# Retrieval compares in bfloat16, six more row dots during the retrieval, and a new order of the last gate stores and tile loads in a two-layer decoder trunk

### Which function is being tuned?

```python
def peer(h, wq, subkeys, u_tab, v_tab):
    """PEER: 8 heads of product-key retrieval over N_KEYS^2 single-neuron experts."""
    def chunk_fn(hc):                                   # 128 positions
        q = (hc @ wq).reshape(t, PEER_HEADS, 2, D_KEY_HALF)
        s = jnp.einsum("thpk,pnk->thpn", q, sk)
        s1, i1 = lax.top_k(s[:, :, 0], PEER_TOPK)       # 16 of 128 keys, twice
        s2, i2 = lax.top_k(s[:, :, 1], PEER_TOPK)
        cand = (s1[..., :, None] + s2[..., None, :]).reshape(t, PEER_HEADS, PEER_TOPK * PEER_TOPK)
        best, j = lax.top_k(cand, PEER_TOPK)
        e = (jnp.take_along_axis(i1, j // PEER_TOPK, axis=-1) * N_KEYS
             + jnp.take_along_axis(i2, j % PEER_TOPK, axis=-1))
        gate = jax.nn.softmax(best, axis=-1)
        act = jax.nn.gelu(jnp.einsum("thkd,td->thk", u_tab[e], hc), approximate=False)
        return jnp.einsum("thk,thkd->td", gate * act, v_tab[e])
```

### What was edited?

Four edits. The compare that finds, for each rank, which of the 50 (or 20) candidates was picked, reads and writes bfloat16 in place of float32, with the ranks innermost; the product with the codes still writes float32, and the sum over candidates reads it with the ranks at a stride. The number of dots amid the retrieval (`EARLY`) goes from 34 to 40 per layer, and the tiles after which GpSimd issues the gathers are listed anew. The eight pieces of the last half of gates are stored two at a time behind tiles 116 to 119, not all ahead of tile 116. SyncE issues the loads of all four last `u` tiles ahead of its wait for the stored gates, where two of them stood behind that wait and behind the first loads of products and gates.

```diff
@@ -86,7 +86,7 @@
-STOPS = ((0, 3, 3, 2, 0, 2), (2, 2, 2, 2, 2, 2), (2, 2, 2, 2, 2, 2))
+STOPS = ((0, 3, 3, 3, 2, 2), (2, 2, 2, 3, 2, 2), (3, 2, 2, 3, 2, 2))
 EARLY = sum(sum(s) for s in STOPS)
 GROUP_TILE = TB * TILES_PER_BLOCK + RING
 BESIDE = 6
@@ -98,8 +98,8 @@
-FETCH_AFTER = (13, 14, 15, 16, 17, 18, 19, 20, 21, 23, 24, 25, 26, 27, 29, 30, 33, 34, 36, 37, 39, 40, 42, 43, 44, 45,
-               47, 48, 50, 51, 54, 55, 57, 58, 59, 60, 62, 63, 64, 65, 66, 67, 68, 69, 70, 71)
+FETCH_AFTER = (13, 14, 15, 16, 17, 18, 19, 20, 21, 22, 23, 24, 25, 26, 27, 28, 29, 31, 32, 34, 35, 37, 38, 39, 40, 41,
+               42, 43, 45, 46, 48, 49, 51, 52, 53, 55, 56, 57, 58, 59, 60, 61, 62, 63, 64, 65, 67, 68, 69, 70, 71, 71)
 assert len(FETCH_AFTER) == EARLY + BESIDE + U_RING
 GROUP_LOWS = range(GROUP_TILE + 4, GROUP_TILE + 1 + GROUPS)
@@ -186,7 +186,7 @@
         cand, code = (cand_both[:, i, :].rearrange("p (a b) -> p a b", b=NCAND) for i in range(2))
         best_v = topk_part(HEADS, TOPK)
         best_i = topk_part(HEADS, TOPK).bitcast(U32)
-        best_f = topk_part(HEADS, TOPK)
+        best_b = sb("best_b", [P, HEADS, TOPK], BF16)
         best_e = topk_part(HEADS, TOPK)
         cand2 = oh_c.rearrange("p a b c -> p (a b c)").bitcast(F32)[:, 0:HEADS * NCAND].rearrange(
             "p (a b) -> p a b", a=HEADS)
@@ -208,7 +208,7 @@
         iota_i = sb("iota_i", [P, P], I32)
         iota_2 = sb("iota_2", [P, P, 2], BF16)
         ident_r = sb("ident_r", [P, P], F32R)
-        iota_f = sb("iota_f", [P, P])
+        iota_r = sb("iota_r", [P, NCAND, HALF_K], BF16)
         var_c = sb("var_c", [P, 2 * TB])
         root_c = sb("root_c", [P, 2 * TB])
         root_t = sb("root_t", [P, 2 * TB])
@@ -247,7 +247,8 @@
         q = part(0, Q_TILES, T)
         work2 = part(2048, 2 * HEADS, NK)
         work2_0 = u_more[:].rearrange("p a (b c) -> p (a b) c", c=NK)
-        pick = [part(4096, HEADS, HALF_K, NFIRST), part(4096 + HEADS * HALF_K * NFIRST, HEADS // 2, HALF_K, NCAND)]
+        pick = [part(4096, HEADS, NFIRST, HALF_K), part(4096 + HEADS * HALF_K * NFIRST, HEADS // 2, NCAND, HALF_K)]
+        pick_oh = part(0, HEADS // 2 * NCAND * HALF_K // 2).bitcast(BF16)
         scores = part(8192, TB, 2 * HEADS, NK)
         gate_st = part(0, 2, NK, HALF)
         g_ring = part(0, RING // 2, DT // HALF, 2 * HALF)
@@ -392,15 +393,13 @@
                         sp.dma_start(g_ring[:, s // 2, :, :], gate_dram[:, :, bass.ds(j4 * (RING // 2) + s // 2, 1), :]
                                      .rearrange("b p o t -> p b (o t)")).then_inc(g_ld[s // 2], 16)
-                for s in range(2):
+                for s in range(RING):
                     load(first - 1, s)
                 for r in range(2):
                     sp.wait_ge(g_st[r], GATE_STORED * ((l + 1) * DB + 1))
                 for s in range(RING):
                     sp.wait_ge(act_st[s], 16 * (l * EXPERT_TILES // RING + 1))
                     load_products(0, s)
-                for s in range(2, RING):
-                    load(first - 1, s)
                 for s in range(RING):
                     load(first, s)
@@ -658,10 +657,12 @@
                             nc.scalar.copy(gate_st[:, half, :, g * GROUP + 4 * w:g * GROUP + 4 * w + 4]
                                            .rearrange("p j t -> p t j"),
                                            ps[2 + w][:].rearrange("p (t j) -> p t j", t=4)).then_inc(S["g_ev"], 1)
-                for piece in range(GATE_PIECES):
-                    store_gates(2 * DB - 1, piece)
                 for j in range(GROUP_TILE + GROUPS, EXPERT_TILES - 1):
                     expert_step(j)
+
+                    at = 2 * (j - GROUP_TILE - GROUPS)
+                    for piece in range(at, min(at + 2, GATE_PIECES)):
+                        store_gates(2 * DB - 1, piece)
                 def prod_hi(grp, s, head=False):
                     grp, s = grp + s // RING, s % RING
@@ -955,7 +956,7 @@
                         ins = V.max_index(best_i[:, h, 8:16], best_v[:, h, 8:16], cand2[:, h, :])
                     then_top(ins)
-                    chained(V.tensor_copy(best_f[:], best_i[:]))
+                    chained(V.tensor_copy(best_b[:], best_i[:]))
                     chained(V.tensor_copy(gate_z[:], best_v[:, :, 0:1].rearrange("p h o -> p (h o)")))
                     V.tensor_tensor(best_v[:], best_v[:], gate_z[:].unsqueeze(2).to_broadcast([P, HEADS, TOPK]),
                                     ALU.subtract).then_inc(S["exp_in"], 1)
@@ -966,15 +967,17 @@
                     def picked(heads, ranks, n, done):
                         nh, nr = heads.stop - heads.start, ranks.stop - ranks.start
+                        at_rank = pick_oh[:, 0:nh * n * nr].rearrange("p (h n r) -> p h n r", h=nh, r=nr)
                         t = pick[n == NCAND][:, 0:nh, :, :]
-                        V.tensor_tensor(t, best_f[:, heads, ranks].unsqueeze(3).to_broadcast([P, nh, nr, n]),
-                                        iota_f[:, 0:n].unsqueeze(1).unsqueeze(1).to_broadcast([P, nh, nr, n]),
+                        V.tensor_tensor(at_rank, best_b[:, heads, ranks].unsqueeze(2).to_broadcast([P, nh, n, nr]),
+                                        iota_r[:, 0:n, :].unsqueeze(1).to_broadcast([P, nh, n, nr]),
                                         ALU.is_equal).then_inc(S["topk"], 1)
                         dve.wait_ge(S["topk"], b * PICK_STEPS + (l * TB * PICK_STEPS + done + 1))
-                        V.tensor_tensor(t, t, code[:, heads, 0:n].unsqueeze(2).to_broadcast([P, nh, nr, n]),
+                        V.tensor_tensor(t, at_rank, code[:, heads, 0:n].unsqueeze(3).to_broadcast([P, nh, n, nr]),
                                         ALU.mult).then_inc(S["topk"], 1)
                         dve.wait_ge(S["topk"], b * PICK_STEPS + (l * TB * PICK_STEPS + done + 2))
-                        V.tensor_reduce(best_e[:, heads, ranks], t, AX_X, ALU.add).then_inc(S["topk"], 1)
+                        V.tensor_reduce(best_e[:, heads, ranks], t.rearrange("p h n r -> p h r n"), AX_X, ALU.add
+                                        ).then_inc(S["topk"], 1)
                         dve.wait_ge(S["topk"], b * PICK_STEPS + (l * TB * PICK_STEPS + done + 3))
                     PICK_STEPS = 9
@@ -1162,7 +1165,7 @@
             dve.wait_ge(S["consts"], 1)
             V.tensor_copy(iota_2[:], iota_i[:].unsqueeze(2).to_broadcast([P, P, 2]))
-            V.tensor_copy(iota_f[:], iota_i[:])
+            V.tensor_copy(iota_r[:], iota_i[:, 0:NCAND].unsqueeze(2).to_broadcast([P, NCAND, HALF_K]))
             dve.wait_ge(S["inputs"], 16 * N_INPUTS)
             dve.wait_ge(S["c_ready"], 1)
             for i in range(KC):
```

### What does the profiler show before the change?

The page is one execution under the profiler, slowest core; times in us unless marked ns, Lnnn a source line. Parts: engine busy times, 40 slices in busy tenths (PEclk is TensorE's granted clock), DMA queues, the critical chain, the costliest instruction groups (busy, mean ns, idle before and its releaser), DMA issues.

```text
span 3029.7 us, 47977 instructions
## 1 busy us (share of the span) xinstructions
PE 2879.3 (95%) x15754; PEld 2552.0 (84%) x15754; DVE 2397.0 (79%) x4326; ACT 1209.4 (40%) x1590; POOL 1242.3 (41%) x788
## 2 busy tenths in 40 slices
PE   4978999999998999999989799999999979999998
PEld 3756899999998788888878589999999968888886
DVE  6965699999994788888855317998999758888887
ACT  2433343446662333333332334333566523333333
POOL 2623478873336222222134334888532452222221
PEclk8989999999999999999999999999999989999999
DMA  6335677789999999999934224878899999999995
GB/s 248 139 121 198 223 240 260 256 282 326 335 347 374 352 354 353 350 357 352 351 132 173 77 73 147 272 260 263 297 340 349 343 356 360 354 352 354 354 352 205
DMA packets 364590, 850.71 MB, mean 281 GB/s; under 512 B 31392, under 2 KB 195360, under 8 KB 363808
## 3 DMA queue, kind: packets, MB, share of 16 engines
q1 hardware_dynamic: 239888, 479.53, 46.4%
q0 software_dynamic: 73728, 268.47, 24.5%
q10 hardware_dynamic: 50832, 100.84, 8.7%
HBM read 741.76 MB, written 106.95 MB: 280 GB/s over the span
## 4 chain that ended last, share of the span: by engine, by line
PE 76%; DVE 15%; DMA 4%; issue 2%; ACT 1%; SPq 0%; POOL 0%; ACTq 0%; another core or an unknown queue 0%; DVEq 0%; POOLq 0%
PE bank L1454 11%; PE bank L1456 11%; PE bank L1455 11%; PE bank L1404 8%; PE bank L1406 8%; PE bank L1405 8%; PE bank L1425 4%; PE bank L1304 4%; PE bank L1306 4%; PE bank L1305 4%; DVE rows L1204 3%; DMA w_raw<-stream 1%; DMA act_dram<-act_words 1%; DVE shared L970 1%; DVE shared L974 1%
## 5 line engine op out<-in xcount | busy, mean ns | idle before, releaser
L550 ACT ACTIVATE w_hi<-w_raw 128x1024 fp32r<-128x1024 f32 x342 | 361.9, 1059 | 674.7 <-PE bank L1456 660.3
L1454 PE MATMUL bank<-w_hi,h_hi 128*128 128x512 f32 x1536 | 600.1, 391 | 13.1 <-DVE w_lo L1083 5.9
L1456 PE MATMUL bank<-w_lo,h_hi 128*128 128x512 f32 x1536 | 599.3, 390 | 0.0
L1455 PE MATMUL bank<-w_hi,h_lo 128*128 128x512 f32 x1536 | 599.2, 390 | 0.0
L492 POOL DMA_INDIRECT shared<-stream,v_idx x256 | 254.3, 993 | 765.1 <-DVE rows L1120 729.3
L1404 PE MATMUL bank<-h_hi,w_hi 128*128 128x384 f32 x1376 | 467.0, 339 | 4.9 <-ACT act_words L628 4.9
L1406 PE MATMUL bank<-h_lo,w_hi 128*128 128x384 f32 x1376 | 461.4, 335 | 0.0
L1405 PE MATMUL bank<-h_hi,w_lo 128*128 128x384 f32 x1376 | 461.3, 335 | 0.0
L1083 DVE TENSOR_TENSOR w_lo<-w_raw,w_hi 128x1024 fp32r<-128x1024 f32 x256 | 313.6, 1225 | 177.3 <-ACT w_hi L550 176.5
L1454 PEld LDWEIGHTS bank<-w_hi,h_hi 128*128 128x128 f32 x1536 | 289.5, 188 | 75.1 <-issue 15.4
L1455 PEld LDWEIGHTS bank<-w_hi,h_lo 128*128 128x128 f32 x1536 | 289.6, 189 | 60.2
(11 more groups left out here) (203 smaller groups left out, 5328.5 us busy)
## 6 DMA issues: line engine op xcount, KB each, us to landing
w_raw<-stream SPq DMA_DIRECT2D x600, 512.0 KB
act_dram<-act_words ACTq DMA_DIRECT2D x256, 192.0 KB
gate_dram<-shared ACTq DMA_DIRECT2D x96, 512.0 KB
shared<-act_dram SPq DMA_DIRECT2D x256, 192.0 KB
shared<-gate_dram SPq DMA_DIRECT2D x128, 384.0 KB
oh_j<-mod_rows SPq DMA_DIRECT2D x60, 512.0 KB, 5.2
oh_ic<-mod_rows SPq DMA_DIRECT2D x20, 512.0 KB, 5.5
shared<-mod_rows SPq DMA_DIRECT2D x16, 512.0 KB, 14.0
```

The source lines that it names most:

```text
L550: nc.scalar.activation(hi_of(grp, s), w_raw[:, s, :], ACT.Copy).then_inc(S["hi_ready"], 1)
L1454: MM(o, p_hi, hi, start=start, stop=False)
L1455: MM(o, p_lo, hi, start=False, stop=False)
L1456: ins = MM(o, p_hi, lo, start=False, stop=stop)
```

### How fast was the old version?

| | us |
|---|---|
| time before, median of 3 runs (lowest to highest) | 3031.65 (3031.23 to 3032.82) |
| the profiled execution: time, span | 3031.38, 3029.7 |
| TensorE matmul busy | 2879.3 (95%) |
| VectorE busy | 2397.0 (79%) |
| GpSimd busy | 1242.3 (41%) |
| ScalarE busy | 1209.4 (40%) |
| mean DMA rate over the span | 281 GB/s |

### What was expected?

The prediction took the end of each layer's u phase to be bound by DMA: 8.4 us from the dots plus 0.5 to 1 from the orders, about 9 per layer, 18 in all, giving 3013.5 us, between 3004 and 3024.

### Faster or slower?

Run time stayed within half a per cent, down by 0.48%.

| | us |
|---|---|
| time after, median of 6 runs (lowest to highest) | 3016.71 (3014.43 to 3017.65) |
| time before, beside it, median of 6 runs | 3031.44 (3028.22 to 3032.82) |
| ratio after to before, 95% interval | 0.9952 [0.9941, 0.9962] |
| profiled execution after: span | 3015.9 |

A forecast was written before the change was run, and what follows sets the result against it.

The forecast's parts named there:

- The six dots are worth 8.4 us per layer: End of each u phase: six dots fewer take 6 x 0.524 MB off, at 373 GB/s 8.4 us per layer.
- The last dot is what releases the v phase: End of layer 0's u phase: the last event that releases the v phase is the last dot, at 985.7 us.
- The new orders of stores and loads are worth 0.5 to 1 us more per layer, from gathers that GpSimd no longer issues late: End of each u phase: stepped stores and earlier loads remove two TensorE waits, mostly in the dots' shadow; 0.5 to 1 us.
- The bfloat16 compare pays for the dots: Retrieval, VectorE: six dots cost 7.3 us per layer; the compare, from 2.87 to about 1.0 us, covers that.
- by up to 20 us per layer: Retrieval, VectorE: twelve compares in bfloat16 give back up to 20 us.
- What is left over is slack, not time: Retrieval: TensorE hardly waits for it now, so VectorE time left after paying for the dots shortens nothing.
- the forecast of 18 us, 9 in each tail: End of each u phase: dots at 8.4 us plus orders at 0.5 to 1, about 9 us per layer, 18 in all.
- The retrieval late by some 12 us, from the strided sum and the crowded gathers: Rival, retrieval: TensorE waits some 12 us per layer for first gates, time about 3038 us; chance of slower 0.05.

### Why was the prediction right, and which of its steps were wrong?

**The main cause.** The kernel went from 3031.44 to 3016.71 us because six gathers of 0.5 MB per layer, and their dots, moved out of a stretch that is bound by DMA into the retrieval, where the DMA engines have room (a share of 0.72 and 239 GB/s before, between 343 and 640 us of layer 0, and 0.75 and 252 GB/s after), and because the bfloat16 compare made room for the dots on VectorE, above all in layer 0. With only the dots put back the kernel took 3032.46 us, as long as before (ratio 1.0003 [0.9993, 1.0013]). With only the compare put back to float32 it took 3040.04 us, no shorter than before (1.0018 [1.0007, 1.003]; four of its ten runs lie at 3028 to 3032 us, six at 3039 to 3043). With compare and dots but both old orders it took 3013.55 us (0.9944 [0.9927, 0.9962]), so those two parts carry all of the gain. The dots without the compare and without the new orders were not run.

**The six dots are worth 8.4 us per layer: right in size, with the new orders in place.** Putting them back lengthened the tail, the time from a layer's last copy of gates to its first v matmul, by 7.9 us in layer 0 (67.2 to 75.1) and by 8.1 us in layer 1. The estimate was the gathers' bytes over the rate of the stretch, 3.1 MB at 373 GB/s. Without the new orders they are worth less there, 5.0 and 6.5 us (71.7 to 66.7 and 72.7 to 66.2, compare alone against compare and dots); the whole time then fell by 0.43% (0.9987 to 0.9944), about 13 us.

**The last dot is what releases the v phase: true before, wrong after.** In the kernel before, the last dot ended at 985.7 us and the first v matmul started at 988.4. In the changed kernel the last dot ends at 961.9 us and the first v matmul starts at 980.6. What it waits for is the first v tile, whose load SyncE issued only at 958.95, behind its wait for the stored gates (over at 954.0), and which landed 18 us later. That the 8 us came true all the same is because the stretch is bound by bytes and not by the one transfer that ends last: with the dots put back there were 10 us in which no engine worked and the DMA engines moved 395 GB/s.

**The new orders of stores and loads are worth 0.5 to 1 us more per layer, from gathers that GpSimd no longer issues late: this step failed.** They took TensorE's pauses away as described, the 7.3 us of stores in one block and the 14 us wait for a `u` tile, and gave nothing back in time: with both orders put back the kernel took 3013.55 us (0.9944) against 0.9952 for the whole change. The idle time of TensorE in the stretch only moved, from several pauses to one gap of 15.6 us in layer 0 and 16.7 us in layer 1. Two things on the path to the v phase changed for the worse. The last gate store is issued later, and SyncE's wait for the stored gates, with the first loads of products, gates and v tiles behind it, ends at 954.0 us and not at 942.3 (940.8 with both orders put back). And GpSimd, no longer held up, issues its first eight v gathers from 956.2 us on and not from 978.8 (970.9 with both orders put back), so 4.2 MB more compete with the loads that start the v phase. Holding them back until the tile had come made the v phase start 10 us earlier after the last copy of gates (56.9 against 67.2 us), and then TensorE stood still for 7.6 us inside the v phase; the time was 3013.12 us (0.994 [0.9924, 0.9957]). Issuing the first two v tiles' loads ahead of the wait for the stored gates made the v phase start 2.4 and 4.9 us earlier after the last copy of gates, at 3011.2 us (0.9933 [0.9917, 0.995]). Both intervals overlap that of the whole change, [0.9941, 0.9962], so neither gain over it is shown. Without the early dots the orders even seem to cost: compare and orders together took 1.0003 [0.9993, 1.0013] and the compare alone 0.9987 [0.9977, 0.9997] of the time before, on two chips, and the tails were 75.1 and 75.9 us with the orders against 71.7 and 72.7 without.

**The bfloat16 compare pays for the dots: right in layer 0; by up to 20 us per layer: wrong.** In the 297 us of layer 0's retrieval VectorE was busy 286.4 us before, 279.1 with the compare alone, 7.4 less, which is what the six dots were said to cost (7.3 us), and 284.5 with the whole change. In the same 297 us of layer 1 it was busy 278.5 us before, 277.3 with the compare alone and 281.0 with the whole change: there the compare gave back only 1.2 us, and the dots went into idle time that VectorE already had. With the compare put back to float32, TensorE idled 8.7 us in this stretch of layer 0 and 1.4 us in that of layer 1. Up to 20 us had been expected in each. The compare itself did nearly as forecast, from 2.87 to 1.13 us (1.0 was said), 33 us less over both layers. But the sum behind it reads float32 with a stride of 32 bytes since the ranks lie innermost, and went from 1.82 to 3.33 us, 34 us more. The prediction named that stride only as its risk, without a price in the sum. What is left is the product, which fell from 59.8 to 49.6 us over both layers, and fewer long stalls. The three steps together take 155.9 us of VectorE after and 165.5 before.

**What is left over is slack, not time: wrong.** TensorE did wait for the retrieval once, 1.9 us at 624 us, with a lower clock behind it (a mean of 0.96 between 600 and 640 us, 1.00 in the changed kernel). The compare alone took the kernel to 3026.0 us (0.9987 [0.9977, 0.9997]), and in the changed kernel the last copy of gates of layer 0 comes 4.0 us sooner than before (913.4 against 917.4). In layer 1 the retrieval had no wait and gained nothing. So the forecast of 18 us, 9 in each tail, was made of other pieces than it said: 3.8 and 5.2 us in the tails (71.0 to 67.2 and 73.0 to 67.8), 4.0 us in the retrieval of layer 0, and about 1 us net elsewhere, 13.8 us of span in all. That the forecast came within 3.2 us of the measured time is in part luck: each tail gained about half of its 9 us, as the orders took back part of what the dots gave, and the 4.0 us of the retrieval, which the forecast had put at nothing, filled some of the hole.

**The retrieval late by some 12 us, from the strided sum and the crowded gathers: did not come, but was near.** With the compare in float32 again, and the sum in order, a delay of that size came about, by a costlier compare and not by the strided sum: the last copy of gates of layer 0 was 12.0 us later than in the changed kernel. VectorE is busy 287 of 297 us in layer 0 there, and some of its operations on SBUF are stretched while GpSimd's subtractions run: one compare took 5.64 us that takes 1.8 undisturbed, and a cast of 0.23 us took 5.41. This agrees with the Trainium skill, "SBUF — State Buffer", section "SBUF: two separate sides", by which VectorE and GpSimd take a shared pair of ports as a lock for a whole instruction, and the loser is blocked. For the strided sum the same page of the Trainium skill says, in its part "Door 1: The DMA port swizzle", that SBUF has lines of 16 bytes and that each access which goes to a new line pays. At 32 bytes every read does, and the trace agrees with a sum 1.8 times as long.

**What stays open.** That the v gathers compete with the first loads was shown with the dots early; that the same competition makes the orders cost 3 to 4 us per tail with the dots late is only argued. The store order and the load order were never put back one at a time, so the later end of the wait for the stored gates (954.0 against 940.8 us) is a rival for that cost which no run here separates from the gathers. Why the runs with the compare in float32 fall into two groups, 3028 to 3032 and 3039 to 3043 us, is not known; the one trace is of the lower group.

### What carries over to other kernels?

In a stretch where the DMA engines are full, count the bytes that must be moved in it and price a change by them; which transfer ends last, and which pause of TensorE an order removes, changed the picture of the waits here but hardly the time. An engine that runs freer may put its own transfers in earlier, and a store that is issued later holds up every load that stands behind the wait for it. A change of layout that makes one operation cheap has to be priced over all operations that read the same tile: here the gain of the compare went into the sum. And VectorE, busy 286 of 297 us in layer 0, had no slack for added work, though TensorE had waited for it only once; at 278 of 297 us, in layer 1, it had.

### What did the runs show of the hardware?

- A VectorE sum over 1600 float32 elements took 1.82 us read in order and 3.33 us read at a stride of 32 bytes (1280 elements: 1.49 and 2.69 us).
- A bfloat16 compare of 1600 elements took 0.99 us where it met nothing. The product of bfloat16 with float32 took 1.82 us where it met nothing, as long as float32 with float32.
- VectorE operations on SBUF took longer by up to the time of two whole GpSimd subtractions (2.4 us each) that ran beside them: a cast of 128 elements per partition went from 0.23 to 5.41 us. The sums did not stretch: in order the longest took 1.82 us, at the stride 3.38.
- With the DMA engines full (a share of 1.03 to 1.06, 395 to 417 GB/s, 925 to 975 us of the changed kernel), a gate store of 512 KB took 21.6 us and a tile load of 512 KB 18 us from issue to landing; the median of all tile loads in that kernel was 5.3 us.
- After a gap of 15 us without matmuls TensorE's granted clock was 0.50, its lower level of 1.2 GHz (975 to 985 us), and 0.91 in the 10 us after that.
